# Second attention: where the softmax division is applied

### What does this kernel compute?

```python
qkv = h @ w_qkv + b_qkv                    # 16 query heads, 2 key/value heads, 64 wide
scores = q . k * 64 ** -0.5 + bias         # keys of a window of 3 chunks of 64; bias by head and distance
m = max(max(scores), sink)                 # one sink per head
p = exp(scores - m)
p = p / (sum(p) + exp(sink - m))
out = (p . v) @ w_o + b_o
x = x + out
```

### What was edited?

After an exponential the probabilities stay as they are, and the transposes wait for the exponentials alone. DVE still forms the four reciprocals of a pair (one per head and half of the tokens), and `prob_done` is now raised by them. At the head of `weigh2(p)` TensorE does four more matmuls into columns 256 to 511 of bank 7: the stationary operand is one column of reciprocals read 64 times over, the moving one the identity, so that each of 64 rows receives the reciprocals of 128 tokens. ACT copies them to SBUF (`spread2`), DVE multiplies bank 7's weighted values by them into an SBUF tile (`divided2`), and `weighed2` on ACT and on DVE then read that tile where they read bank 7. A semaphore `o_full` counts both new steps. The order on ACT and DVE is rewritten to fit.

```diff
@@ TensorE
-                pe.wait_ge(value_biased, 1)
+                pe.wait_ge(key_biased, 2)
...
             def flip2(p, a):
-                pe.wait_ge(prob_done, 2 * NH1 + p + 1)
+                pe.wait_ge(exp_done, 2 * NH1 + 5 * p + 2 * a + 2)
                 pe.wait_ge(pt_done, NH1 + 2 * p + a)
...
             def weigh2(p):
+                pe.wait_ge(prob_done, 2 * NH1 + p + 1)
+                pe.wait_ge(o_full, 2 * p)
+                for t in range(2):
+                    for a in range(2):
+                        i = 2 * a + t
+                        nc.tensor.matmul(bank[7][64 * a:64 * a + 64, T + t * P:T + (t + 1) * P],
+                                         st[:, p % 2, i:i + 1].broadcast_to([P, 64]), ident, start=True, stop=True)
                 pe.wait_ge(pt_done, NH1 + 2 * p + 2)
-                pe.wait_ge(o_lo, 4 + p)
@@ ACT
-            sc.activation(kk[:, 2, :], kk[:, 2, :], ACT.Identity, bias=pcol("bv", 0)).then_inc(value_biased, 1)
+            sc.activation(kk[:, 2, :], kk[:, 2, :], ACT.Identity, bias=pcol("bv", 0)).then_inc(key_biased, 1)
...
+            def spread2(p):
+                act.wait_ge(pv_done, 4 + p + 1)
+                sc.activation(sq[:, p % 2, :], bank[7][:, T:2 * T], ACT.Copy).then_inc(o_full, 1)
+
             def weighed2(p):
-                act.wait_ge(pv_done, 4 + p + 1)
-                sc.activation(oh2[:, p, :], bank[7][:, 0:T], ACT.Copy).then_inc(o_hi, 1)
+                act.wait_ge(o_full, 2 * p + 2)
+                sc.activation(oh2[:, p, :], (ssum, rsq)[p % 2][:], ACT.Copy).then_inc(o_hi, 1)
...
             for p in range(5):
                 turned2(p, 0)
                 if p:
+                    spread2(p - 1)
+                turned2(p, 1)
+                if p:
                     weighed2(p - 1)
-                turned2(p, 1)
                 softmax2(p + 1)
...
+            spread2(4)
+            turned2(5, 0)
             weighed2(4)
-            turned2(5, 0)
             turned2(5, 1)
             softmax2(6)
+            spread2(5)
+            softmax2(7)
             weighed2(5)
-            softmax2(7)
             turned2(6, 0)
             turned2(6, 1)
+            spread2(6)
+            turned2(7, 0)
             weighed2(6)
-            turned2(7, 0)
             turned2(7, 1)
+            spread2(7)
             weighed2(7)
@@ DVE
                 link(ve.tensor_tensor(s_[:, 8:12], s_[:, 8:12], s_[:, 12:16], ADD))
-                link(ve.reciprocal(s_[:, 0:4], s_[:, 8:12]))
-                ins = None
-                for a in range(2):
-                    for t, w in enumerate((slice(0, P), slice(P, KX))):
-                        i = 2 * a + t
-                        ins = ve.tensor_scalar(s2[:, p % 2, a, w], s2[:, p % 2, a, w], s_[:, i:i + 1], None, MUL)
-                ins.then_inc(prob_done, 1)
+                ve.reciprocal(s_[:, 0:4], s_[:, 8:12]).then_inc(prob_done, 1)
+
+            def divided2(p):
+                v.wait_ge(o_full, 2 * p + 1)
+                if p >= 2:
+                    v.wait_ge(o_hi, 4 + p - 1)
+                ve.tensor_tensor((ssum, rsq)[p % 2][:], bank[7][:, 0:T], sq[:, p % 2, :], MUL).then_inc(o_full, 1)
 
             def weighed2(p):
                 v.wait_ge(o_hi, 4 + p + 1)
-                lo(ol2[:, p, :], bank[7][:, 0:T], oh2[:, p, :]).then_inc(o_lo, 1)
+                lo(ol2[:, p, :], (ssum, rsq)[p % 2][:], oh2[:, p, :]).then_inc(o_lo, 1)
...
                 before_exp(p + 1)
                 if p:
-                    weighed2(p - 1)
+                    divided2(p - 1)
                 if p < 4:
                     query(p + 2)
+                if p:
+                    weighed2(p - 1)
...
             before_exp(6)
+            divided2(4)
+            split_half(1)
             weighed2(4)
-            split_half(1)
             before_exp(7)
+            after_exp(6)
+            divided2(5)
+            after_exp(7)
             weighed2(5)
-            after_exp(6)
-            after_exp(7)
             split_half(0)
+            divided2(6)
             weighed2(6)
             split_half(1)
+            divided2(7)
             weighed2(7)
```

More of the change, by code:

```diff
@@ L489, in program @@
         key_biased, query_biased = sem("key_biased"), sem("query_biased")
-        value_biased = sem("value_biased")
+        o_full = sem("o_full")
         tr_done, pt_done, pv_done = sem("tr_done"), sem("pt_done"), sem("pv_done")
```

### What did one profiled run look like?

How to read it: one execution, slowest core, us unless ns; L and a number is a source line. 1 busy time by engine, 2 the same in 40 slices (tenths; PEclk the granted TensorE clock), 3 DMA queues, 4 the chain that set the end, 5 groups by cost and what they waited for, 6 DMA issues and landing times.

```text
span 1677.6 us, 26252 instructions
## 1 busy us (share of the span) xinstructions
PE 1655.6 (99%) x10086; PEld 1462.6 (87%) x10086; DVE 1397.6 (83%) x1410; ACT 1119.6 (67%) x1129; POOL 216.3 (13%) x205
## 2 busy tenths in 40 slices
PE   9999999999999999999999999999999999999998
PEld 9979999999999998888888888888888888888876
DVE  7998899758866657698888888888988888888888
ACT  5336687653544446677777777777777777777766
POOL 5100455423300011070000000000000000000120
PEclk9999999999999999999999999999999999999999
DMA  8435696794555555389999999999999999999995
GB/s 341 149 126 201 229 420 258 176 296 152 200 193 187 199 203 156 128 332 423 388 384 392 365 390 383 363 391 388 368 383 383 370 381 384 387 384 354 383 387 242
DMA packets 76846, 512.47 MB, mean 305 GB/s; under 512 B 9504, under 2 KB 9952, under 8 KB 18912
## 3 DMA queue, kind: packets, MB, share of 16 engines
q1 hardware_dynamic: 70128, 486.09, 74.8%
q0 software_dynamic: 6496, 25.32, 5.6%
q10 hardware_dynamic: 144, 0.00, 0.0%
HBM read 487.22 MB, written 24.15 MB: 305 GB/s over the span
## 4 chain that ended last, share of the span: by engine, by line
PE 87%; DVE 8%; ACT 3%; DMA 1%; issue 1%; DVEq 0%; SPq 0%; ACTq 0%
PE psum L850 27%; PE psum L852 27%; PE psum L851 27%; DVE wlo L1793 2%; PE psum L903 2%; DVE acc L1880 2%; PE psum L1302 1%; ACT whi L1386 1%; DMA wraw<-weights 1%; PE psum L1162 0%; PE psum L1270 0%; DMA xres<-x 0%; ACT s L1612 0%; PE psum L942 0%; ACT p2T L1620 0%
## 5 line engine op out<-in xcount | busy, mean ns | idle before, releaser
L1793 DVE TENSOR_TENSOR wlo<-wraw,whi 128x2048 fp32r<-128x2048 f32 x443 | 1009.9, 2280 | 187.8 <-ACT whi L1718 108.6
L1718 ACT ACTIVATE whi<-wraw 128x2048 fp32r<-128x2048 f32 x336 | 645.0, 1920 | 224.8 <-PE psum L852 215.4
L850 PE MATMUL psum<-whi,xgh 128*128 128x512 f32 x896 | 354.5, 396 | 1.7 <-DVE wlo L1793 1.7
L852 PE MATMUL psum<-whi,xgl 128*128 128x512 f32 x896 | 350.4, 391 | 0.0
L851 PE MATMUL psum<-wlo,xgh 128*128 128x512 f32 x896 | 349.2, 390 | 0.0
L850 PE MATMUL psum<-ah,whi 128*128 128x256 f32 x1040 | 290.8, 280 | 1.4 <-DVE al L1837 1.2
L851 PE MATMUL psum<-al,whi 128*128 128x256 f32 x1040 | 288.3, 277 | 0.0
L852 PE MATMUL psum<-ah,wlo 128*128 128x256 f32 x1040 | 288.2, 277 | 0.0
L1386 ACT ACTIVATE whi<-wraw 128x2048 fp32r<-128x2048 f32 x103 | 196.9, 1913 | 102.8 <-PE psum L852 102.8
L850 PEld LDWEIGHTS psum<-whi,xgh 128*128 128x128 f32 x896 | 168.4, 188 | 36.0 <-DVE wlo L1793 2.6
L852 PEld LDWEIGHTS psum<-whi,xgl 128*128 128x128 f32 x896 | 168.3, 188 | 36.0
(11 more groups left out here) (356 smaller groups left out, 2175.7 us busy)
## 6 DMA issues: line engine op xcount, KB each, us to landing
wraw<-weights SPq DMA_DIRECT2D x452, 1024.0 KB, 5.7
expert_rows<-zeros POOLq DMA_DIRECT2D x1, 8729.5 KB, 47.4
expert_outs<-zeros POOLq DMA_DIRECT2D x1, 4608.0 KB, 66.9
expert_outs<-ysb SPq DMA_DIRECT2D x8, 512.0 KB, 7.0
xgt<-expert_rows SPq DMA_DIRECT2D x8, 512.0 KB, 6.4
bias_rows<-ttab POOLq DMA_DIRECT2D x1, 3072.0 KB, 37.4
btab<-bias_rows POOLq DMA_DIRECT2D x4, 384.0 KB, 7.2
xres<-x SPq DMA_DIRECT2D x2, 512.0 KB, 5.4
```

What stands on the lines that cost most here:

```text
L850: nc.tensor.matmul(out, lh, rh, start=start, stop=False)
L852: return nc.tensor.matmul(out, ll, rh, start=False, stop=stop)
L1718: sc.activation(whi[:, (GS + j) % NS, :], wraw[:, g % NW, :], ACT.Copy).then_inc(hi_done, 1)
L1793: return ve.tensor_tensor(dst, value, hi.bitcast(f32), SUB)
```

### How fast was the old version?

| | |
|---|---|
| runs | 1679.37 us median of 3 (1678.95 to 1679.5) |
| the profiled execution | 1679.48 us |
| its span in the trace | 1677.6 us |
| mean granted TensorE clock | 0.999 of full speed |
| TensorE busy | 1655.6 us, 99% of the span |
| VectorE busy | 1397.6 us, 83% |
| ScalarE busy | 1119.6 us, 67% |
| GpSimd busy | 216.3 us, 13% |
| DMA | 512.47 MB, mean 305 GB/s |

### What happened to the run time?

New time over old: 1.0019, so close to no change.

The changed kernel takes 1682.19 us in the median of 20 runs (1681.25 to 1687.74), the kernel before 1679.39 us in 20 runs beside it (1678.07 to 1684.51). The medians are 2.80 us apart. The ratio is 1.0019, 95% interval 1.0013 to 1.0025, which is 3.2 us slower, between 2.2 and 4.2: clear of no change, while the interval straddles the line of 0.2% that the prediction drew at 3.4 us. The profiled execution took 1682.48 us with a span of 1680.6, 3.0 more than before. Some executions of nearly every kernel, here two of the 20 and one of the 20 beside them, take 3 to 9 us more than the fastest, and the last column of the table of experiments leaves them out.

The account below looks back on a forecast made before the run. The prediction took a closed ring of TensorE and ScalarE in the attention loop as the bound. From 1679.48 us, terms reaching +2.53, +2.66, +2.8, +3.4, +4.0 and +4.5, less 0.1, gave 1683.9 us, range 1681.0 to 1687.5.

Parts of the forecast that it names:

- the second rival: Attention loop: ScalarE finds weighed2 done in a gap and a later projection part covers the last chain; 1682.2 us, chance 0.20.
- the ring: Attention loop: TensorE, ScalarE, TensorE in a closed cycle; a pass grows from 5.71 to 6.57 us, with weighed2 at 0.40.
- The wait for the scaling: Transposes after scores2: no longer held by VectorE, -0.15 us in each of passes 1 to 4, -0.05 in pass 0.
- The matmuls: Head of weigh2: four added matmuls per pair, 0.54 us plus 0.07 for a second wait, 0.61 in all.
- Pass 4, +0.13: flip2(4,1) behind scores2(5): was held by ACT at 2.62 us, now TensorE alone needs 2.75; total goes from +2.53 to +2.66.
- Pairs 5 to 7: Later pairs: total rises to +2.8 at flip2(5,1), +3.4 after weigh2(5), +4.0 after 0.31 shows twice in pairs 6 and 7.
- The last chain, +0.53: Pair 7's weighted values: spread2, divided2 and weighed2 end 2.82 us behind weigh2's start, wanted at 2.29; total +4.5.
- weighed2 waits for nobody: ScalarE in the loop: divided2 ends at 1.76 us, ACT's preceding copy ends its place at 1.78; a tie, no wait.
- VectorE falls behind nowhere: VectorE in the loop: loses 1.01 us of scaling, gains 0.34 for divided2, and delays nothing.
- A microsecond lost before 694 us goes to the end unchanged: Behind the attention: TensorE waits only 0.2 us between 690 and 1000 us, so any shift reaches the end in full.
- The matmuls run in pairs: Against the rival that the added matmuls run unpaired: 0.42 us more per pair, +2.9 on top, 1686.8 us, chance 0.12.
- Nothing came out faster: Against the rival that the matmuls fit TensorE's waits and only removed waits count: 1678.7 us, chance 0.06.

Follow-up runs that it names:

- e3: Kernel before, with ScalarE's weighed2(p-1) moved behind turned2(p, 1) and no instruction added: 1680.21 us, against 1679.39 for the kernel before beside it.
- e1: Kernel before, with the four scaling instructions left out and the transposes waiting for the exponentials: 1678.91 us, against 1679.39 for the kernel before.
- e5: Changed kernel, with the reciprocal matmuls done for pair 0 alone and 28 matmuls left out: 1681.80 us, against 1678.97 for the kernel before.
- e7: Changed kernel, with pair 7 alone divided as before (no reciprocal matmuls, spread2 or divided2 for it): 1681.40 us, against 1678.97 for the kernel before.
- e4: Changed kernel, with weighed2(p-1) moved behind the query bias on ScalarE and behind after_exp on VectorE: 1682.42 us, against 1679.39 for the kernel before.
- b3: Kernel before, with the query tiles scaled and biased one pass earlier, nothing else: 1680.05 us, against 1679.82 for the kernel before.

### Why was the prediction right, and which terms were off?

The forecast was +4.5 us (1683.9, range 1681.0 to 1687.5); it came to 1682.19. Direction, mechanism and most places were right, and the size was 40% too high against the 3.2 us of the ratio. The time alone would not have told: 1682.2 was also the price of the second rival, in which the ring doesn't take weighed2 in. The passes of 6.34 us and the row of weighed2 between copy and exponentials decide for the forecast's mechanism, and e3 shows it by itself. By its steps:

- *The wait for the scaling is worth 0.15 a pass.* Right: 0.15, 0.10 and 0.16 in e1, and scores2 to flip2 is 0.86 in the changed kernel. Pass 0 was put at 0.05 and gave 0.19: the transposes there follow the job's last matmul by 0.12 when nothing holds them (645.28, 645.40), not by the 0.20 that I took from a step with a wait.
- *The ring, 6.57 us a pass.* The members were right and the sum 0.23 too high, from two terms. **The matmuls** were 0.61 + 0.81 with weigh2; they are 0.49 + 0.76. Eight records in 0.49 are 0.061 each, under my nearest row's 0.068; the 0.07 for the second wait isn't there in these passes, and weigh2 runs 0.05 quicker with matmuls ahead of it (0.80 again without them, in e5). **weighed2** was 0.40, is 0.32. I had taken the query bias as the nearest row, and that is an activation with a bias operand; a plain copy from SBUF costs 0.05 more than one from PSUM, start to start (0.32 against 0.27). The Trainium skill, page "VectorE: DVE Perf Modes", section on the TRN2 errata, has the two sources 52 cycles apart, an estimate of 0.04 us, which agrees. Its totals, by the prediction's estimate 0.40 and 0.36, fit the copies' durations in the traces (0.42 and 0.38), not the time to the next instruction, with which the prediction compared them.
- *Pass 4, +0.13.* It was +0.01: with the matmul term 0.17 smaller TensorE alone needs 2.58 there, under the 2.62 by which ScalarE holds it. *Pairs 5 to 7.* 0.33 + 0.43 + 0.13 + 0.15 against 0.14 + 0.6 + 0.62: ahead of scores2(7) the later weighed2 weighed more than I gave it, as in e3 (+0.27 there), and pairs 6 and 7, behind ScalarE's copies, showed 0.13 and 0.15 and not 0.31 each, of which e5 and e7 leave 0.09 to 0.10 standing without the matmuls.
- *The last chain, +0.53.* Right: a wait of 0.43 and 0.12 in the matmul behind it, and e7 takes both away.
- *weighed2 waits for nobody; VectorE falls behind nowhere.* Right in the timelines of the loop. *A microsecond lost before 694 us goes to the end unchanged.* Wrong by half a microsecond: the lag is 3.45 us at the residual step, 3.37 behind the routing and 3.0 at the end. Rows 12 end at 1000 us; the one place behind it where TensorE waits, for granules at 1612 to 1620 us (1.7 us before, 1.5 after), lies outside them. The prediction named a changing shift as a sign against it, and a small one is there.
- *Rivals.* The matmuls run in pairs. The ring does take weighed2 in. Nothing came out faster. But the sum was too high, the result lies on the 0.2% line, and my 0.72 for slower was too sure. With the two terms as measured the same working gives 1.8 at scores2(5), nothing in pass 4, 0.1 for pair 5, 0.43, 2 x 0.14 and 0.5, about +3.1.

### What carries over to other kernels?

In this loop, a closed ring over two engines, work cost its full length wherever it stood on the ring, though each of them showed idle time, and little or nothing where another wait ended later; so write down the ring with its start-to-start times before moving anything, and look for what stands in an engine's list ahead of the step that the other engine waits for. Taking work from an engine that is hardly on the ring (here 8 us of VectorE) gained only the few tenths by which it was last, and an extra hop between engines was paid at the end of the stage, where nothing hid it. A moved step lands behind everything that its new neighbour issues, a weight granule among it.

### What did the runs show that I had not expected?

TensorE sometimes works 4% slower for a while, and the granted clock doesn't show it. The profiled execution of e4 was 4.4 us late before the attention began, and only there. The table by windows, whose first pair is TensorE's busy time and its matmuls in 25 us, first of the kernel before, then of e4 (this part of the code is the same in both):

```profile
225.00:250.00 25.00, 25.00 (x223) 25.00 (x222) 22.68 (x34) 20.45 (x32) 11.99 (x10) 1.00 1.02 419
```

```profile
225.00:250.00 25.00, 25.00 (x214) 25.00 (x213) 22.48 (x34) 18.53 (x29) 12.54 (x10) 1.00 1.02 420
325.00:350.00 25.00, 25.00 (x223) 25.00 (x223) 13.35 (x11) 12.49 (x14) 4.30 (x6) 1.00 0.98 165
```

214 matmuls instead of 223 in the same time, 4% fewer, with TensorE busy throughout and a granted clock of 1.00 in both; from 325 us on the count is 223 again. In the profiled executions of e5 and b3 the same happened from 450 to some 640 us, and they reach the attention 7.3 and 7.1 us late. It also comes in short pieces. Between scores2(7) and pair 6 the kernel before and e3 do the same 36 matmuls, before in 4.21 us and in e3 in 4.35:

```profile
678.06 0.38 PE L850 MATMUL psum<-oh,whi 128*128 128x256 f32 x1
...
682.27 0.49 PE L1162 MATMUL psum<-con,s 128*128 128x128 f32 x3
```

```profile
678.90 0.39 PE L850 MATMUL psum<-oh,whi 128*128 128x256 f32 x1
...
683.25 0.49 PE L1162 MATMUL psum<-con,s 128*128 128x128 f32 x3
```

Why, no run here tells. In the three traces of long executions it is more than the whole effect studied, which is the reason for taking a stretch as the yardstick; that the long executions without a trace have the same cause isn't shown.
